# Six plain pairs ahead of the seven-product pairs, a new entry into them, and three low parts of input sums on GpSimd

**Trace summary.** How to read it: one execution, slowest core, us unless ns; L and a number is a source line. 1 busy time by engine, 2 the same in 40 slices (tenths; PEclk the granted TensorE clock), 3 DMA queues, 4 the chain that set the end, 5 groups by cost and what they waited for, 6 DMA issues and landing times.

```text
span 1872.3 us, 26654 instructions
## 1 busy us (share of the span) xinstructions
PE 1813.4 (97%) x9912; PEld 1539.2 (82%) x9912; DVE 1039.6 (56%) x1679; ACT 772.8 (41%) x1246; POOL 886.7 (47%) x674
## 2 busy tenths in 40 slices
PE   9699999999999999999799999999999999999998
PEld 7599988887788667888699988888877888888887
DVE  7887766324766654245886772257655365455312
ACT  4455552222232463233555552245444444444222
POOL 4244455467666624554244464443433454444542
PEclk9799999999999999999899999999999999999999
DMA  5122233243232212322123333232112222223331
GB/s 185 51 97 103 102 106 109 85 130 107 88 96 88 96 41 78 112 91 90 56 91 114 102 106 103 85 116 90 68 68 79 90 90 101 93 97 95 95 94 53
DMA packets 55198, 175.23 MB, mean 94 GB/s; under 512 B 6400, under 2 KB 10752, under 8 KB 55088
## 3 DMA queue, kind: packets, MB, share of 16 engines
q1 hardware_dynamic: 54848, 173.37, 28.6%
q10 hardware_dynamic: 240, 0.36, 0.1%
HBM read 166.63 MB, written 2.10 MB: 90 GB/s over the span
## 4 chain that ended last, share of the span: by engine, by line
PE 85%; DVE 8%; issue 3%; ACT 3%; POOL 0%; DMA 0%; SPq 0%; ACTq 0%; DVEq 0%; POOLq 0%
PE acc L2002 20%; PE acc L2004 20%; PE acc L2003 20%; PE acc L2202 4%; PE acc L2207 4%; PE acc L2203 4%; DVE aux L1356 2%; PE acc L2107 1%; PE acc L2109 1%; PE acc L2108 1%; DVE w_lo L1365 1%; DVE comb_raw L1327 1%; DVE comb L1345 1%; ACT w_hi L878 1%; PE aux L2358 1%
## 5 line engine op out<-in xcount | busy, mean ns | idle before, releaser
L708 POOL TENSOR_TENSOR w_lo<-w_raw,w_hi 128x512 fp32r<-128x512 f32 x482 | 635.9, 1343 | 680.6 <-ACT w_hi L815 680.6
L815 ACT ACTIVATE w_hi<-w_raw 128x1024 fp32r<-128x1024 f32 (+2 forms) x241 | 245.9, 1028 | 473.3 <-PE acc L2004 401.1
L2002 PE MATMUL acc<-u_hi,w_lo 128*128 128x512 f32 x968 | 386.7, 399 | 0.2 <-DVE gcum L1876 0.2
L2004 PE MATMUL acc<-u_hi,w_hi 128*128 128x512 f32 x968 | 377.2, 390 | 0.0
L2003 PE MATMUL acc<-u_lo,w_hi 128*128 128x512 f32 x968 | 377.0, 389 | 0.0
L2202 PE MATMUL acc<-comb,w_hi 128*128 128x256 f32 x1008 | 257.2, 287 | 38.1 <-ACT tmp L888 33.1
L728 POOL TENSOR_TENSOR w_lo<-w_raw,w_hi 128x512 fp32r<-128x512 f32 x108 | 154.0, 1427 | 267.0 <-ACT w_hi L878 267.0
L2203 PE MATMUL acc<-comb,w_hi 128*128 128x256 f32 x1008 | 255.3, 285 | 0.0
L2202 PEld LDWEIGHTS acc<-comb,w_hi 128*128 128x128 f32 x1008 | 195.7, 194 | 41.5 <-ACT tmp L888 36.0
L2002 PEld LDWEIGHTS acc<-u_hi,w_lo 128*128 128x128 f32 x968 | 181.7, 188 | 46.5 <-issue 8.6
L2003 PEld LDWEIGHTS acc<-u_lo,w_hi 128*128 128x128 f32 x968 | 181.8, 188 | 38.9 <-issue 2.6
(11 more groups left out here) (382 smaller groups left out, 3269.0 us busy)
## 6 DMA issues: line engine op xcount, KB each, us to landing
w_raw<-in_w_up SPq DMA_DIRECT2D x132, 512.0 KB, 3.4
w_raw<-in_w_mix SPq DMA_DIRECT2D x67, 512.0 KB, 3.7
w_raw<-in_w_down SPq DMA_DIRECT2D x48, 512.0 KB, 3.5
w_raw<-in_w_gla SPq DMA_DIRECT2D x30, 512.0 KB, 3.2
w_raw<-in_w_down SPq DMA_DIRECT2D x24, 384.0 KB, 3.1
w_raw<-in_w_ple SPq DMA_DIRECT2D x10, 512.0 KB, 3.5
tmp<-tmp SPq DMA_DIRECT2D x36, 64.0 KB, 2.0
h<-in_xT SPq DMA_DIRECT2D x8, 256.0 KB, 6.4
```

The costliest lines, as they stand in the source:

```text
L708: ins = pool.tensor_tensor(w_lo[:, slot, part], w_raw[:, slot, part], w_hi[:, slot, part].bitcast(F32), ALU.subtract)
L815: act.activation(w_hi[:, slot, 0:width], w_raw[:, slot, 0:width], ACT.Copy).then_inc(hi_ready, 1)
L2002: pe.matmul(o, w_lo[:, slot, columns], x_hi, start=first, stop=False)
L2004: return pe.matmul(o, w_hi[:, slot, columns], x_hi, start=False, stop=last)
```

**Old kernel.**

| what | value |
|---|---|
| time, median of 3 runs | 1874.21 us (1874.05 to 1874.23) |
| the profiled execution | 1874.09 us, span 1872.3 us |
| TensorE busy | 1813.4 us (97%) |
| VectorE busy | 1039.6 us (56%) |
| GpSimd busy | 886.7 us (47%) |
| ScalarE busy | 772.8 us (41%) |
| chain that ended last, by engine | TensorE 85%, VectorE 8%, issue 3%, ScalarE 3% |
| mean granted TensorE clock | 0.991 of full speed |
| granted clock, second of 40 slices (46.8 to 93.6 us) | 7 tenths |
| the normalisation into `comb_raw`, first FFN | 16 instructions of VectorE, 40.66 to 49.15 us |

**Task.**

```python
def rms_norm(x, g):
    xf = x.astype(jnp.float32)
    y = xf * lax.rsqrt(jnp.mean(xf * xf, axis=-1, keepdims=True) + EPS)
    return (y * g.astype(jnp.float32)).astype(x.dtype)

def swiglu(x, w_gate, w_up, w_down):
    return (jax.nn.silu(x @ w_gate) * (x @ w_up)) @ w_down
```

**Modification.** PLAIN goes from 4 to 6 and EARLY from 8 to 6. ScalarE now multiplies `h` by the norm's gain into the unused half of `comb_raw`, and VectorE multiplies that by `rstd` in four instructions of 128 x 1024. The combinations are split at other places between the plain pairs, and the low parts of three of the seven (those of "g2", "s4" and "u2") are made by GpSimd, ahead of its first work on the seven-product pairs and behind the last plain slab. In the last pair TensorE takes the third product before those of banks b and c, and ScalarE splits the first slab of the down-projection inside the last period. Two new semaphores, the new argument of ScalarE's `ffn_up` (the norm's name) and the two calls that pass it are left out of the diff here.

```diff
-PLAIN = 4
-EARLY = 8
+PLAIN = 6
+EARLY = PLAIN
...
         def q_count(f, p, of):
-            return 5 * pair_no(f, p) + ("g1", "s2", "g2", "s3", "s1").index(of) + 1
+            order = ("g1", "s2", "g2", "s3", "s1") if p < KF - 1 else ("g1", "s2", "s1", "g2", "s3")
+            return 5 * pair_no(f, p) + order.index(of) + 1
...
                 n0 = plan.first[name][0]
+                for of in COMBS[4:]:
+                    q = PRODUCTS.index(of)
+                    pool.wait_ge(comb_hi, comb_count(f, of))
+                    pool.tensor_tensor(comb[:, q, :, 1, :], comb_raw[:, q, :, 1, :], comb[:, q, :, 0, :].bitcast(F32), ALU.subtract).then_inc(comb_lo_pool, 1)
                 for p in range(PLAIN, KF):
...
-                def plain_pair(p, split_a, split_b, first=False):
-                    split_a()
-                    if first:
-                        split_b()
+                def plain_gate(p):
+                    if f == 0 and p == 0:
                         act.wait_ge(first_scaled, 1)
                     else:
                         act.wait_ge(tile_freed, t0 + 2 * p + 1)
                     act.activation(gate_t[:, p % 2, :], gate_t[:, p % 2, :], ACT.Silu).then_inc(gate_act, 1)
                     hidden_hi(p, up_t[:, p % 2, :])
-                    if not first:
-                        split_b()
+
+                def apply_gain():
+
+                    for c in range(KD):
+                        q = 0 if c < QUART else 2
+                        act.activation(comb_raw[:, q:q + 4:3, c % QUART, 0, :], h[:, c, :].rearrange("p (a b) -> p a b", a=2), ACT.Copy,
+                                       scale=col(norm, c)).then_inc(gained_up, 1)
...
                         unit_hi(p + 1, "g2", hi_ready)
-                    if PLAIN <= p - 1 < EARLY:
-                        hidden_hi(p - 1, up_t[:, (p - 1) % 2, :])
+                    else:
+                        done[0] = d0
+                        split_slabs(d0 + 1)
                     left_gate(p)
...
             root(6)
-            ffn_up(1, "up2", "down2")
+            ffn_up(1, "up2", "down2", "ffn2_norm")
             ffn_down("down2", 3, lambda m: col("ple_norm", m))
...
-                    for c in range(KD):
-                        lo, hi = (0, 3) if c < QUART else (2, 5)
-                        for half, q in enumerate((lo, hi)):
-                            tok = slice(half * HALF, (half + 1) * HALF)
-                            ins = dve.scalar_tensor_tensor(comb_raw[:, q, c % QUART, 1, :], h[:, c, tok], col(gain, c), rstd[:, tok],
-                                                           ALU.mult, ALU.mult)
-                        ins.then_inc(u_normed, 1)
+                    for i, q in enumerate((0, 3, 2, 5)):
+                        if i % 2 == 0:
+                            dve.wait_ge(gained_up, KD * f + (i // 2 + 1) * QUART)
+                        tok = slice(i % 2 * HALF, (i % 2 + 1) * HALF)
+                        dve.tensor_tensor(comb_raw[:, q, :, 1, :], comb_raw[:, q, :, 0, :], rstd[:, tok].unsqueeze(1).to_broadcast([P, QUART, HALF]),
+                                          ALU.mult).then_inc(u_normed, 1)
                 def combine():
-                    dve.wait_ge(u_normed, KD * (f + 1))
+                    dve.wait_ge(u_normed, 4 * (f + 1))
                     b11, b12, b21, b22 = (raw_comb(of) for of in ("g1", "s3", "g2", "s4"))
...
                     dve.wait_ge(part_copied, part_count(f, p, 3))
+                    if p == KF - 1:
+                        dve.wait_ge(q_done, q_count(f, p, "s3"))
                     dve.tensor_tensor(up_t[:, p % 2, HALF:S], acc[:, bank_of(name, p, "c"), 0:HALF], part_3, ALU.add).then_inc(right_ready, 1)
...
                     dve.wait_ge(tile_freed, t0 + 2 * p + 2)
-                    to = up_t[:, p % 2, :] if p < EARLY else hid_raw[:, p - EARLY, :]
-                    dve.scalar_tensor_tensor(to, up_t[:, p % 2, :], -1.0, gate_t[:, p % 2, :], ALU.mult, ALU.mult).then_inc(prod_ready, 1)
+                    dve.scalar_tensor_tensor(hid_raw[:, p - EARLY, :], up_t[:, p % 2, :], -1.0, gate_t[:, p % 2, :], ALU.mult, ALU.mult).then_inc(prod_ready, 1)
...
                         product(p - 1)
-                    if PLAIN <= p - 1 < EARLY:
-                        hidden_lo(p - 1, up_t[:, (p - 1) % 2, :])
                     if more:
...
                 def late_hidden(k):
-                    if k < EARLY + 6:
-                        dve.wait_ge(q_done, q_count(f, KF - 1, "s3" if k < EARLY + 2 else "s1"))
-                    else:
-                        dve.wait_ge(tile_done, t0 + 2 * (KF - 1) + (1 if k < EARLY + 10 else 2))
+                    if k < EARLY + 4:
+                        dve.wait_ge(q_done, q_count(f, KF - 1, "s1"))
+                    elif k < EARLY + 12:
+                        dve.wait_ge(tile_done, t0 + 2 * (KF - 1) + (1 if k < EARLY + 8 else 2))
                     hidden_lo(k, hid_raw[:, k - EARLY, :])
...
                 combine()
-                split_comb("g1")
                 plain_pair(2)
-                split_comb("s1")
-                split_comb("s2")
+                for of in ("g1", "s1", "s2"):
+                    split_comb(of)
+                plain_pair(3)
+                split_comb("s3")
                 sums_loaded(PLAIN)
                 for of in ("s3", "s1", "s2", "s4"):
                     add(PLAIN, of)
+                plain_pair(4)
                 sum_low(PLAIN, "s2")
-                split_comb("s3")
-                plain_pair(3)
                 sum_low(PLAIN, "s3")
-                for of in ("g2", "s4", "u2"):
-                    split_comb(of)
+                plain_pair(5)
                 for p in range(PLAIN, KF):
                     period(p)
-                late_hidden(EARLY)
-                late_hidden(EARLY + 1)
+                for k in range(EARLY, EARLY + 4):
+                    late_hidden(k)
                 right_up(KF - 1)
-                for k in range(EARLY + 2, EARLY + 6):
+                for k in range(EARLY + 4, EARLY + 8):
                     late_hidden(k)
                 left_up(KF - 1)
                 product(KF - 1)
-                for k in range(EARLY + 6, KF):
+                for k in range(EARLY + 8, KF):
                     late_hidden(k)
...
                     if p == PLAIN:
-                        pe.wait_ge(comb_lo, comb_count(f, of))
+                        if COMBS.index(of) < 4:
+                            pe.wait_ge(comb_lo, 4 * f + COMBS.index(of) + 1)
+                        else:
+                            pe.wait_ge(comb_lo_pool, 3 * f + COMBS.index(of) - 3)
                     if of[0] == "s":
...
-                def finish(p):
-
-                    pe.wait_ge(part_copied, part_count(f, p, 3))
-                    multiply(p, "s4", "a", False).then_inc(tile_done, 1)
-                    pe.wait_ge(right_ready, pair_no(f, p) + 1)
-                    multiply(p, "u2", "c", False).then_inc(tile_done, 1)
-
-                for p in range(PLAIN, KF):
+                def bank_a(p):
                     if p < PLAIN + 2:
                         pe.wait_ge(tile_freed, t0 + 2 * PLAIN - BANKS + p - PLAIN + 1)
                     else:
                         pe.wait_ge(gate_act, GATES_FFN[f] + p - 1)
                     multiply(p, "g1", "a", True).then_inc(q_done, 1)
-                    if p > PLAIN:
-                        finish(p - 1)
+
+                def second(p):
                     pe.wait_ge(part_copied, part_count(f, p, 1))
                     multiply(p, "s2", "a", False).then_inc(q_done, 1)
+
+                def bank_b(p):
                     pe.wait_ge(tile_freed, t0 + 2 * p - 1)
                     multiply(p, "g2", "b", True).then_inc(q_done, 1)
+
+                def bank_c(p):
                     pe.wait_ge(tile_freed, t0 + 2 * p)
                     multiply(p, "s3", "c", True).then_inc(q_done, 1)
+
+                def third(p):
                     pe.wait_ge(part_copied, part_count(f, p, 2))
                     multiply(p, "s1", "a", False).then_inc(q_done, 1)
-                finish(KF - 1)
+
+                def gate_end(p):
+                    pe.wait_ge(part_copied, part_count(f, p, 3))
+                    multiply(p, "s4", "a", False).then_inc(tile_done, 1)
+
+                def up_end(p):
+                    pe.wait_ge(right_ready, pair_no(f, p) + 1)
+                    multiply(p, "u2", "c", False).then_inc(tile_done, 1)
+
+                for p in range(PLAIN, KF - 1):
+                    bank_a(p)
+                    if p > PLAIN:
+                        gate_end(p - 1)
+                        up_end(p - 1)
+                    second(p)
+                    bank_b(p)
+                    bank_c(p)
+                    third(p)
+                bank_a(KF - 1)
+                gate_end(KF - 2)
+                second(KF - 1)
+                up_end(KF - 2)
```

(51 more changed lines are left out.)

**Effect.** New time over old: 0.9885, so faster.

| | median us | lowest to highest | runs |
|---|---|---|---|
| before | 1874.22 | 1874.05 to 1874.89 | 4 |
| changed | 1852.41 | 1851.76 to 1854.71 | 4 |

The ratio is 0.9885, 95% interval 0.9868 to 0.9902: 21.8 us faster. The forecast was 1837 us with a range of 1829 to 1850, so the direction held and the gain came out at 59% of the 37 us forecast. The profiled execution of the changed kernel took 1854.71 us (span 1852.9); it is the longest of the four, so its account is for a gain of 19.4 us in the span.

A forecast was written before the change was run, and what follows sets the result against it. VectorE and ScalarE preparation, not TensorE, bounds the seven-product entry. Gross 37.7 + 4.6 + 3.1 - 2.4 = 43.0 us, less 6 charged, about 37 us saved: 1837 us, range 1829 to 1850.

The forecast's parts named there:

- The 0.76 us waits of the early pairs: Gaps at pairs whose hidden part is split inside a period; three more per FFN were to go, 4.6 us saved.
- the charge for what comes instead: At the entries, for GpSimd's low parts being late and the last plain gate finishing after its tile: 3 us per FFN.
- 37.7 of lost time: At the entries into the seven-product pairs, 21.8 us lost in the first FFN and 15.9 in the second, all returned.
- A second term: In each FFN's last pair, splitting the first down slab earlier can remove the 1.57 us wait, 3.1 us in all.
- GpSimd's 8.1 us: At the entry, GpSimd's time for three low parts of 1024 columns behind the last slab: 3 x 2 x 1.34 us.
- The way to slower that the forecast named: ScalarE's in-order queue starves TensorE of plain slabs in four tiles per FFN, clock falls: some 1880 us; slower 0.02.

**Why the prediction was wrong in size.**

**The main cause of the gain was called.** The forecast said that the entry into the seven-product pairs waits for VectorE and ScalarE, that two more plain pairs cost about 1.2 us per FFN (1.6 measured: 21.80 us for two plain pairs against 20.16 for two of the others) and give the preparation about 22 us to hide in. The waits of 5.04 and 11.46 us at the first entry and 11.88 us at the second did vanish. With six plain pairs and the combination work spread between them, but the low parts on VectorE and the normalisation and the last pair's order as before, the kernel took 1858.6 us, 15.4 us of the 21.8 gained. The 0.76 us waits of the early pairs, which the forecast put down to hidden chunks split inside a period, also went.

**The step that failed is the charge for what comes instead.** It read "I charge 3 us per FFN, 6 in all". At the two entries the profile after has 9.8 us of waits (6.5 and 3.3) and some 6 us of TensorE below full clock behind them (estimated from the granted clock of three windows, 0.54 to 0.66): about 16 where 6 were charged. From the first plain tiles behind the norm to a point well inside the seven-product pairs, the two FFNs together became 25.1 us shorter, where the forecast's terms for this stretch give 33.9: 37.7 of lost time and 4.6 of small waits returned, less 2.4 for the plain pairs and the 6.

**A second term had the wrong sign.** The end of the FFN, from the last 60 products to the third tile of the down-projection, was booked as 3.1 us saved. It became 4.8 us longer (118.92 to 121.32 us and 119.77 to 122.13). With 1.1 us more ahead of these stretches, where the other kernels scatter nearly as much, these make the 19.4 us that the profiled execution gained; it is the longest of the four runs. Four things are in these two.

- *VectorE is held up by GpSimd.* The forecast counted GpSimd's 8.1 us as GpSimd's alone and asked only when its queue would be through. In the trace VectorE's instructions with two tensors in SBUF take 2.40 and 2.11 us during these 8.0 us, for 0.69 otherwise, and VectorE reaches the last plain gate 2.5 us late. Without the three low parts the kernel took 1846.7 us, 5.7 us less, and these instructions were back at 0.69; in the profiled execution about half of the gain is shorter waits and half TensorE's clock, which no longer falls behind them. Putting the low parts back on VectorE cost 3.6 us more (1856.0), so moving them was still right: held-up time of 3.1 us stood against 3.85 us of own work. The Trainium skill, in "SBUF — State Buffer", section "Who interferes with whom", says that a VectorE instruction with two SBUF inputs contends with a GpSimd instruction that reads SBUF, over a pair of ports that is an exclusive lock. The trace agrees: the product that began at 76.79 ended at 79.19, 0.54 us behind the end of GpSimd's second low part at 78.65.
- *The wait behind the last plain pair is set by VectorE.* The forecast named VectorE and ScalarE together there; the profile names ScalarE's copy. With that copy moved ahead of the last plain gate, the wait went from 2.75 and 2.73 us to 0.47 and returned 11.5 us later in the same pair, as 2.57 and 4.05 us; the kernel took 1856.7 us, 4.3 more. In the changed kernel VectorE has two gaps of 0.7 us in the 9.7 us from the last plain gate's eviction to the left half of that pair's gate.
- *A plain tile waits for VectorE as well.* The 1.84 us at 56.36 end with an eviction that stands behind VectorE's input combinations. The charge has no term for it. In the kernel with the six plain pairs alone, and so with the old normalisation, this wait was 3.29 us.
- *The end was priced by one wait alone.* The wait of 1.57 us for the first down slab did go. But the third product now follows the up product of the pair before directly, and waits 0.99 us while VectorE reads that pair's partial sum and ScalarE overwrites it; and the last product waits 1.77 us for a sum that VectorE makes behind four late low parts. With that sum moved ahead of the low parts the kernel took 1850.5 us: the end of the first FFN became 2.7 us shorter, that of the second stayed, as the late low parts made its first down tile wait instead (3.0 us for 1.5). With the old order the kernel took 1854.7 us, 2.3 more with ranges that overlap, but its profiled execution shows no such gain: its ends took 120.3 and 122.8 us. These are longer than before too. EARLY went from 8 to 6 with PLAIN, so sixteen hidden chunks and not fourteen are split at the end of each FFN; the forecast gave that no price, and no run changes it alone.

**What is worked out by difference and was not run alone:** the parts beside the plain pairs bring 6.2 us (1858.6 less 1852.4). If they add up, 3.6 (GpSimd's low parts) and 2.3 (last pair) leave some 0.3 us for the new normalisation; its four VectorE instructions took 7.91 us in the first FFN beside GpSimd's slabs, the sixteen before 8.49. The profiled executions divide it otherwise: 2.4 us for the normalisation at the two entries, 2.1 for the low parts, and nothing for the last pair. So the shares of these three are not settled.

**What stays open:** some 1.5 of the 3.6 us of the low parts on VectorE are in no row of the two profiled executions. The way to slower that the forecast named, plain slabs late behind ScalarE's queue, cost one wait: 0.48 us in the changed kernel's profile, where TensorE ran at the lower clock just ahead of it, and 2.06 to 2.08 us in four of the other kernels, where it didn't (granted clock 1.00 from 57 to 62).

**What to carry to other kernels.**

Hiding preparation behind more of the ordinary work pays as long as the two forms cost nearly the same (21.80 against 20.16 us here), but count what the engine that did the preparation still has to do when the ordinary work ends, and what else the stage's end then has to do (4.8 us here). Before work goes from VectorE to GpSimd, look at what VectorE runs in that time: with two SBUF inputs it pays most of it back as delay, while evictions from PSUM go on untouched. Moving the instruction that a wait names helps only if the engine behind it has slack; look for the engine without gaps first.

**What the runs showed of the hardware.**

VectorE's float32 tensor_tensor of 128 x 512 with both inputs in SBUF took 0.69 us with GpSimd idle and up to 2.40 us while GpSimd ran tensor_tensor (1.79, 2.11 and 2.40 in the rows of one entry). With one input in PSUM it took 0.68 to 0.70 us in both cases. GpSimd's instruction of 128 x 1024 took 2.39 to 2.85 us in that time, so it was held up too, by less. And waits of 1.77 to 2.75 us on TensorE were followed by stretches at a mean granted clock of 0.54 to 0.66 in four places of the changed kernel, while the 1.77 us wait in its second FFN was followed by none (1.00 from 1081 to 1091), nor was the 2.15 us wait at the first entry without the three low parts (1.00 from 83 to 90).
